# Attention steps in a new order, and three places for the output products

## What was changed

The steps get a new order. `qk` only writes scores; the exponential is a step of its own (`exp`), and in the sample tile the scores beyond the first bank are as well (`qk2`). The combination (`comb`) and the division (`div`) are steps, too. In tiles with more than one group of transposes the second map's exponential stands behind the first group, the maximum of the next unit's first map ahead of the combination, and in the sample tile pieces of the next unit's scores between the groups. Transposes of maps that need no combination wait for the exponential instead of for the reciprocal. The output products have three places: tiles at positions 1 and 3 of the order take banks 4 and 5, the last one banks 0 and 1, the others banks 2 and 3 as before; the score slot of narrow tiles moves from bank 4 to bank 1 for this. Tiles 1 and 2 deal out 2 instead of 3 product steps per unit, the transposes of a finished tile's outputs come at the head of the unit after, and at the end of the layer `rows` of all tiles left stand behind the last transposes.

```diff
@@ -87,8 +87,10 @@
 
 
 FIRST_PROJ = 3
-QUOTA = {0: 3, 1: 3, 2: 3, 3: 3, 4: 2, 5: 2, 6: 1}
+QUOTA = {0: 3, 1: 2, 2: 2, 3: 3, 4: 2, 5: 2, 6: 1}
 YTR = 2
+NARROW_MIX = (1, 3)
+NARROW_END = 7
 LAST_ROWS = [("tm", "cv", 3), ("tm", "cv", 4)]
 
 
@@ -118,6 +120,16 @@
 def proj_steps(t):
 
     return KT if t == SAMPLE else 2 * KT
+
+
+def mix_place(n):
+
+    return 1 if n in NARROW_MIX else 2 if n == NT - 1 else 0
+
+
+def same_place(n):
+
+    return [m for m in range(n) if mix_place(m) == mix_place(n)]
 
 
@@ -127,9 +139,15 @@
     waiting = []
     finish = []
     hold = [FIRST[ORDER.index(SAMPLE) + 1] + FIRST_PROJ]
-
-    def qk(i):
-        return [("qk", i, m) for m in range(maps_of(i))]
+    begun = [0]
+
+    def scores(i):
+
+        if not begun[0] <= i < len(units):
+            return []
+        begun[0] = i + 1
+        return [[("qk", i, m)] + ([("qk2", i, m)] if units[i][0] == SAMPLE else []) + [("exp", i, m)]
+                for m in range(maps_of(i))]
 
     def take(i, most):
 
@@ -140,36 +158,53 @@
             most -= 1
             if q == proj_steps(ORDER[n]) - 1:
                 new.append(("square", n))
-                finish.append(n)
-                hold[0] = i + 2
+                late = 2 if mix_place(n + 1) == mix_place(n) else 1
+                finish.append((i + 1, n))
+                if late == 2:
+                    hold[0] = i + 2
         return new
 
-    steps += qk(0) + LAST_ROWS
+    steps += sum(scores(0), []) + LAST_ROWS
     for i, (t, kind, h) in enumerate(units):
         nk = -(-width(t) // P)
         groups = [("tr", i, g) for g in range(-(-nk // 4))]
-        nxt = qk(i + 1) if i + 1 < len(units) else []
-        rows_now = [("rows", finish.pop(0))] if finish else []
+        rows_now = [("rows", finish.pop(0)[1])] if finish and finish[0][0] <= i else []
         quota = QUOTA.get(t, 0)
         pv = [("pv", i - 1)] if i else []
-        steps += nxt[:1]
+        div = [("div", i - 1)] if i else []
+        n = NTH[i]
+        ytr = []
+        if i - FIRST[n] == YTR + 1 and n:
+            ytr = [("ytr", n - 1)]
+            waiting += [(n - 1, q) for q in range(proj_steps(ORDER[n - 1]))]
+        nxt = scores(i + 1)
+        one, two = (nxt + [[], []])[:2]
+        own = [("comb", i)]
+        plain = t == SAMPLE or kind == "B"
         if len(groups) == 1:
-            steps += take(i, 1) + pv + rows_now + nxt[1:] + take(i, quota - 1) + groups
+            head = one[:-1] + ytr + one[-1:] + own if plain else own + one[:-1] + ytr + one[-1:]
+            steps += head + take(i, 1) + pv + rows_now + two + take(i, quota - 1) + groups + div
+        elif t == SAMPLE:
+            ahead = []
+            if i + 2 < len(units) and maps_of(i + 1) == maps_of(i + 2) == 1:
+                ahead = scores(i + 2)[0]
+            steps += one[:-1] + ytr + one[-1:] + own + rows_now + two[:-1]
+            if ahead and len(ahead) == 3:
+                steps += groups[:1] + ahead[:1] + groups[1:2] + ahead[1:2] + groups[2:] + pv + ahead[2:] + div
+            elif ahead:
+                steps += groups[:1] + ahead[:1] + groups[1:2] + pv + groups[2:] + ahead[1:] + div
+            else:
+                steps += groups[:1] + two[-1:] + pv + groups[1:] + div
         else:
-            steps += rows_now + nxt[1:] + take(i, 1) + groups[:1] + take(i, quota - 1) + pv + groups[1:]
-        n = NTH[i]
-        if i - FIRST[n] == YTR and n:
-            steps.append(("ytr", n - 1))
-            waiting += [(n - 1, q) for q in range(proj_steps(ORDER[n - 1]))]
+            steps += one[:-1] + ytr + one[-1:] + own + rows_now + two[:-1]
+            steps += take(i, 1) + groups[:1] + two[-1:] + take(i, quota - 1) + pv + div + groups[1:]
     last = len(units)
     hold[0] = last
-    steps.append(("pv", last - 1))
-    steps += [("rows", n) for n in finish]
+    steps += [("pv", last - 1), ("div", last - 1)]
     while waiting:
         hold[0] = last
-        new = take(last, 2 * KT)
-        steps += new + ([("rows", new[-1][1])] if new[-1][0] == "square" else [])
-    steps.append(("ytr", NT - 1))
+        steps += take(last, 2 * KT)
+    steps += [("ytr", NT - 1)] + [("rows", n) for _, n in finish]
     waiting += [(NT - 1, q) for q in range(proj_steps(ORDER[-1]))]
     hold[0] = last
@@ -391,7 +429,8 @@
         tbank = ps[:, 6 * BANK:7 * BANK]
         obank = ps[:, 7 * BANK:7 * BANK + 2 * DC]
 
-        mixb = ps[:, 2 * BANK:4 * BANK].rearrange("p (s b) -> p s b", s=2)
+        banks = ps[:, :].rearrange("p (s b) -> p s b", b=BANK)
+        mixbs = [banks[:, 2:4, :], banks[:, 4:6, :], banks[:, 0:2, :]]
 
         SEMS = []
@@ -582,12 +621,12 @@
             d = [den[0:r, (f + m) % 4:(f + m) % 4 + 1] for m in range(2)]
             rr = [rden[0:r, 2 * (i % 2) + m:2 * (i % 2) + m + 1] for m in range(2)]
             if kind == "B":
-                vec.reciprocal(rr[0], d[0]).then_inc(comb_ready, 1)
+                link(vec.reciprocal(rr[0], d[0]))
                 return
             if t == SAMPLE:
                 link(vec.reciprocal(rr[0], d[0]))
                 r1 = rr[0][NSA:P, :]
-                vec.tensor_tensor(r1, r1, nlam[NSA:P, :], ALU.mult).then_inc(comb_ready, 1)
+                link(vec.tensor_tensor(r1, r1, nlam[NSA:P, :], ALU.mult))
                 return
             vec.reciprocal(rr[0], d[0])
@@ -1130,7 +1169,7 @@
                     act.wait_ge(sel_ready, len(SCORED))
                     nmap = 0
                     for s in STEPS:
-                        if s[0] == "qk":
+                        if s[0] == "exp":
                             i, m = s[1], s[2]
                             r, w = P, width(ATT[i][0])
                             c = nmap % 4
@@ -1138,9 +1177,9 @@
                             if i >= 2:
                                 last = TJOB[("tr", i - 2, groups_of(i - 2) - 1)]
                                 act.wait_ge(t_filled, last + 1)
-                            ins = nc.scalar.activation(ex[2 * (i % 2) + m][0:r, 0:w], on_slot(s, w, r), ACT.Exp,
+                            ins = nc.scalar.activation(ex[2 * (i % 2) + m][0:r, 0:w], on_slot(("qk", i, m), w, r), ACT.Exp,
                                                        bias=negm[0:r, c:c + 1], accum_out=den[0:r, c:c + 1])
-                            drains(ins, s)
+                            drains(ins, ("qk", i, m))
                             nmap += 1
                         elif s[0] == "tm":
@@ -1442,12 +1482,11 @@
                     first = {i: MAPS.index(("qk", i, 0)) for i in range(len(ATT))}
                     nmap = 0
                     for s in STEPS:
-                        if s[0] == "qk":
+                        if s[0] == ("qk2" if s[0] != "qk" or ATT[s[1]][0] == SAMPLE else "qk"):
+                            s = ("qk",) + s[1:]
                             i, m = s[1], s[2]
                             r, w = P, width(ATT[i][0])
                             c = nmap % 4
-                            if m == 0 and i >= 1:
-                                combine(dve, link, i - 1, first[i - 1])
                             wait_filled(dve, s)
                             if nmap >= 4:
                                 wait_drained(dve, MAPS[nmap - 4])
@@ -1455,18 +1494,16 @@
                                .then_inc(negm_ready, 1)
                             nmap += 1
                         elif s[0] == "tr":
-                            i, g = s[1], s[2]
-                            if g == 0 and i == len(ATT) - 1:
-                                combine(dve, link, i, first[i])
-                            if ATT[i][1] == "B":
-                                evac_pT(dve, vec.tensor_copy, i, g)
-                            if g == 0 and i >= 1:
-                                divide(dve, i - 1, link)
-                        elif s[0] == "pv" and s[1] == len(ATT) - 1:
+                            if ATT[s[1]][1] == "B":
+                                evac_pT(dve, vec.tensor_copy, s[1], s[2])
+                        elif s[0] == "comb":
+                            combine(dve, link, s[1], first[s[1]])
+                        elif s[0] == "div":
                             divide(dve, s[1], link)
                         elif s[0] == "rows":
                             n = s[1]
                             r = rows(ORDER[n])
+                            mixb = mixbs[mix_place(n)]
                             dve.wait_ge(rso_ready, n + 1)
                             if n == 0:
@@ -1660,15 +1697,23 @@
                     nqk = 0
                     seen_sample = False
                     for s in STEPS:
-                        if s[0] == "qk":
+                        if s[0] in ("qk", "qk2"):
                             i, m = s[1], s[2]
                             t, kind, h = ATT[i]
                             r, w = P, width(t)
                             if t == SAMPLE and not seen_sample:
```

(40 more changed lines are left out.)

## What the kernel has to compute

```python
# B heads: the keys chosen by an index score, softmax over them, 4 heads of 64
s = jnp.einsum('bqhd,bqkhd->bqhk', q, k_sel).astype(jnp.float32) * (B_HEAD_DIM ** -0.5)
p = jax.nn.softmax(s, axis=-1)
y_b = jnp.einsum('bqhk,bqkhd->bqhd', p, v_sel)
# C heads: the difference of two softmax maps, 4 heads, then a norm per head
p = jax.nn.softmax(jnp.where(mask, jnp.einsum('bqhid,bkhid->bhiqk', q, k) * (C_HALF ** -0.5), -jnp.inf))
o = jnp.einsum('bhqk,bkhe->bqhe', p[:, :, 0] - lam * p[:, :, 1], v)
y_c = rmsnorm(o, subln) * (1.0 - lam_init)
# output
mix = jnp.einsum('ble,ed->bld', jnp.concatenate([y_a, y_b, y_c], axis=-1), w_out)
x = x + rmsnorm(mix, norm_post)
```

## Baseline

| | before |
|---|---|
| median time of 3 runs | 1716.8 us |
| time of the profiled execution | 1713.17 us |
| span of the profiled execution | 1711.4 us |
| PE (TensorE matmul) busy | 1579.6 us (92%) |
| DVE (VectorE) busy | 1130.6 us (66%) |
| ACT (ScalarE) busy | 626.8 us (37%) |
| POOL (GpSimd) busy | 425.3 us (25%) |
| one maximum on VectorE (L1454, 204 of them) | 784 ns in the mean |
| granted TensorE clock, mean | 0.973 of full speed |
| PE busy in 480 to 840 us (attention of the first layer), nine slices of 40 us | 36.7, 33.3, 36.1, 34.8, 37.7, 36.5, 38.4, 37.9, 35.2 us |
| granted clock in the same nine slices | 0.96, 0.87, 0.91, 0.97, 0.94, 0.91, 1.00, 1.00, 0.95 |

### Profiler output for the unedited kernel

The page is one execution under the profiler, slowest core; times in us unless marked ns, Lnnn a source line. Parts: engine busy times, 40 slices in busy tenths (PEclk is TensorE's granted clock), DMA queues, the critical chain, the costliest instruction groups (busy, mean ns, idle before and its releaser), DMA issues. The chain is left out here.

```text
span 1711.4 us, 21022 instructions
## 1 busy us (share of the span) xinstructions
PE 1579.6 (92%) x7276; PEld 1083.2 (63%) x7298; DVE 1130.6 (66%) x2456; ACT 626.8 (37%) x1227; POOL 425.3 (25%) x540
## 2 busy tenths in 40 slices
PE   6999999999988889999859999999999888899996
PEld 3566566688876755567435665666888667555663
DVE  3478999948963655465134789999589646545550
ACT  2285520228143333333022756202280433333330
POOL 2001621520020344342120016205200213444411
PEclk9999999999998999999979999999999999999999
DMA  5100001321050311110151000013210503111101
GB/s 175 53 25 25 25 25 50 100 76 35 1 185 4 113 38 58 40 38 32 49 187 53 25 25 25 25 50 99 65 47 0 183 6 117 42 52 37 51 24 56
DMA packets 39177, 99.19 MB, mean 58 GB/s; under 512 B 8672, under 2 KB 27616, under 8 KB 34720
## 3 DMA queue, kind: packets, MB, share of 16 engines
q1 hardware_dynamic: 39072, 97.85, 17.3%
HBM read 66.84 MB, written 18.14 MB: 50 GB/s over the span
## 5 line engine op out<-in xcount | busy, mean ns | idle before, releaser
L1551 PE MATMUL ps<-r_xn,r_w 128*128 128x384 f32 (+1 forms) x1728 | 555.3, 473 | 12.3 <-DVE r_xn L1218 7.5
L1551 PEld LDWEIGHTS ps<-r_xn,r_w 128*128 128x128 f32 x1728 | 326.0, 191 | 195.7 <-issue 18.5
L1319 DVE TENSOR_SCALAR_CACHE_REDUCE r_ix<-r_sc,smi 128x768 bf16<-128x768 f32 (+6 forms) x380 | 342.0, 962 | 2.2
L1141 ACT ACTIVATE r_sc<-ps,sm 128x1024 f32<-128x1024 f32 (+8 forms) x204 | 155.7, 764 | 346.4 <-DVE sm L1454 339.2
L1454 DVE TENSOR_REDUCE sm<-ps 128x1 f32<-128x1024 f32 (+8 forms) x204 | 157.2, 784 | 121.8 <-PE ps L1699 52.1
L1627 PE MATMUL ps<-r_w,r_xn 128*128 128x256 f32 x1024 | 223.4, 380 | 0.0
L1627 PEld LDWEIGHTS ps<-r_w,r_xn 128*128 128x128 f32 x1024 | 193.9, 190 | 27.3 <-issue 1.0
L1736 PEld LDWEIGHTS ps<-r_vg,r_w 128*128 128x128 f32 (+1 forms) x1176 | 149.9, 194 | 52.9 <-issue 25.4
L1736 PE MATMUL ps<-r_vg,r_w 128*128 128x64 f32 (+1 forms) x1176 | 151.9, 274 | 6.3 <-DVE r_w L613 3.0
L1717 PE MATMUL ps<-ident,r_sc 128*128 128x128 f32 (+1 forms) x684 | 118.0, 282 | 39.1 <-ACT r_w L570 28.1
L1775 PE MATMUL ps<-r_xn,r_ag 128*128 128x512 f32 x256 | 137.5, 644 | 14.4 <-DVE r_res L1481 11.4
(11 more groups left out here) (244 smaller groups left out, 2068.5 us busy)
## 6 DMA issues: line engine op xcount, KB each, us to landing
r_w<-w_in SPq DMA_DIRECT2D x28, 1024.0 KB, 4.9
r_xn<-w_out SPq DMA_DIRECT2D x2, 4096.0 KB, 13.5
y<-r_res SPq DMA_DIRECT2D x16, 512.0 KB, 2.9
r_vg<-x SPq DMA_DIRECT2D x8, 512.0 KB, 9.9
r_xn<-ckT SPq DMA_DIRECT2D x2, 2048.0 KB, 8.3
r_xn<-vcache SPq DMA_DIRECT2D x2, 2048.0 KB, 13.8
o_v<-r_vg SPq DMA_DIRECT2D x4, 1024.0 KB, 11.1
r_sc<-x SPq DMA_DIRECT2D x8, 512.0 KB, 4.9
```

What stands on the lines that cost most here:

```text
L1141: ins = nc.scalar.activation(ex[2 * (i % 2) + m][0:r, 0:w], on_slot(s, w, r), ACT.Exp, bias=negm[0:r, c:c + 1], accum_out=den[0:r, c:c + 1])
L1319: ins = vec.tensor_scalar(unsel[t][0:rows(t), :], sc[t][0:rows(t), :], b, None, op, ALU.add, accum_out=cnt[0:rows(t), c:c + 1])
L1551: ins = nc.tensor.matmul(on_ring(key, cn), w[:, k, P * s:P * (s + 1)], xnT[:, k, c0:c0 + cn], start=(k == 0), stop=(k == KT - 1))
```

## A guess before measuring

TensorE was taken to bound the attention, leaving its idle time and clock to win. Gains of 16 us less 3 us cost make 13 us per layer, 26 us in two: 1716.8 - 26 = 1691 us, range 1670 to 1710.

## Measured

Run time went up by 0.89%.

The changed kernel took 1734.24 us (median of 5, 1715.7 to 1735.53), against 1716.8 us for the kernel before in the same comparison (median of 5, 1710.59 to 1719.81). The ratio is 1.0089, with a 95% interval of 1.0058 to 1.0119: slower by 0.9%.

What follows compares the result with a forecast made beforehand.

Steps and rivals of the forecast that it cites:

- 0.2 us each would cost 3 us per layer: Tiles of two transpose groups: the next map's maximum ahead of the combination costs 0.2 us in some 16 units.
- a little clock back: Sample and first tiles: fewer gaps return some granted clock, an estimated 2 us per layer.
- The strongest way to the other side: Late combinations hold transposes back 1.1 us in all 16 units, 18 us per layer against 16 won: 1721 us; slower 0.10.
- The end of a layer: Last token tile's products: a third place removes their wait and slow run, 3.07 + 2.98 = 6.1 us per layer.
- The other waits of products for a drained place: Output products elsewhere, including ahead of the sample tile's: waits of 2.6 and 1.4 us mostly go, 3 us won per layer.
- the 5 us forecast as won back: Second group of transposes: of 11.0 us waiting for ScalarE's copies and 4.7 us for VectorE's, 5 us return per layer.
- the whole term: Cost of the combination behind the next maximum in tiles of two transpose groups: 3 us per layer.
- The whole of the gains: All savings in a layer's attention before the cost of late combinations: 16 us per layer.

## Looking back

### Why the prediction was wrong

**The main cause.** The changed kernel lets VectorE take the next unit's first maximum ahead of the combination of the present one, in C heads of the wide tiles. This order costs 56 us: with that order alone put into the kernel before, the time rose from 1719.0 to 1775.1 us, and with it alone taken out of the changed kernel, the combination first again, it fell from 1733.5 to 1677.8 us, which is 41 us under the kernel before. The rest of the change won those 41 us, and the sum of both is the loss that was measured.

**The step that failed: "0.2 us each would cost 3 us per layer".** The prediction saw that the next maximum would run ahead of the combination, and put it at 0.2 us in each of some 16 units. Measured were 23.2 us in 16 places in 480 to 850 us of the first layer, 1.45 us each, where it had been 0.7 us in all. The error was to take a near-zero wait before (0.7 us) for room. The timeline of before has the room: in a unit of tile 7 the combination ended at 488.45 and the transposes began at 489.09, so 0.64 us were free, and the maximum put in front takes 1.22 us. (The 0.78 us per maximum and 0.95 us per combination that the prediction went by are means over wide and narrow tiles; in tile 7 they are 1.22 and 1.28 us.) More is lost than that difference, since the maximum can't start when VectorE is free: it needs scores that TensorE writes just ahead of those transposes. Before, the combination ran under these scores; after, it starts at 490.79, 1.7 us behind the end of the next unit's first map (489.05). From 489.05 to the transposes it is 3.17 us: 1.22 us of maximum, 0.5 us of small operations, 1.28 us of combination and some 0.2 us between them; only the scores of a second map (1.06 us) cover part of it. That gives idle gaps of 2.11 us, and of 3.17 us where the next unit has one map.

**The second half of that step: the clock.** The prediction expected fewer gaps and a little clock back. The late combination alone lengthened TensorE's busy time by 29.4 us beside 35.0 us of idle time, at a mean granted clock of 0.955 against 0.973. A price that counts only the waits is too low by nearly half. The Trainium skill, "TensorE: Matmul & The Clock Gate", Part 1, says that "the default state is throttled, and activity releases the throttle"; the traces agree in direction: in 480 to 600 us the granted clock was 0.83 with the late combination alone (TensorE busy for 96.5 of 120 us), 0.91 before (106.1 us), and 1.00 with the combination first and the rest of the change (107.3 us). The busy time of a stretch does not fix it, though: the changed kernel, in its profiled execution of 1715.7 us, had 0.91 at 101.5 us.

**The side that was named.** The strongest way to the other side was this very mechanism, at 1.1 us per unit and 1721 us. The mechanism was right, its size too small (1.45 us, and no clock in it), and its weight in the forecast far too low: 0.10 for slower. The measured 1734.24 us lie outside 1670 to 1710 us.

**What held.** The end of a layer, forecast at 6.1 us per layer, gave 9.65 - 5.0 = 4.6 us in the first: the third place for the last tile's products took the wait and the half clock away, and a wait of 1.35 us for the copy of transposed outputs, which the forecast put at nothing, stayed. The other waits of products for a drained place (forecast to go mostly) went. Waits for ScalarE's copies fell from 11.0 to 2.5 us in the changed kernel (480 to 850 us); part of that is only because the combination is waited for instead, for with the combination first they are 6.2 us, close to the 5 us forecast as won back. Over the whole attention of both layers that kernel waited 12.4 us for these copies (6.2 + 6.2) against 28.1 us before (13.6 + 14.5). It still waited 11.0 us for the combination (4.8 + 6.2) against 1.4 us before: in the timeline the copy ahead of the second exponential makes the combination late there too. That is 9.6 us more, where the whole term was forecast at 6 us, and for another reason. The whole of the gains was forecast at 16 us per layer, 32 us in two, and the kernel with the combination first was 41.2 us quicker than the kernel before. Of the 37.2 us between their profiled spans, 21.3 us are idle time of TensorE and 15.9 us busy time, at a clock of 0.983 against 0.973. How these split among places, copies and score pieces in the sample tile was not measured by runs of their own.

### What to carry to other kernels

Before an operation is put ahead of another on an in-order engine, read from the timeline two times: how long the second had been done when its consumer began, and when the input of the first is there. If that input comes from the consumer's own engine, just ahead of the consumer, everything behind it starts late, however little waiting the kernel showed before. "When the matmul engine is idle waiting for other engines to finish their work, optimize those engines that are blocking the critical path to keep the matmul engine going", says the Trainium skill, "Perfetto Trace Analysis", Optimization Strategies; here the wait that cost most, for the combination, was hardly in the trace before (0.7 us in 480 to 850 us): the new order made it. A change of several parts should be measured in parts: here 41 us won were hidden behind 56 us lost.

### What the hardware showed

One and the same program spread by 20.5 us over 15 executions (the kernel before by 16.8 us over 18), and the clock carries the spread. Of 15 executions of the changed kernel three took 1715.7, 1718.53 and 1725.95 us, at mean granted clocks of 0.975, 0.973 and 0.969; the other twelve took 1729.5 to 1736.2 us at 0.962 to 0.967. Two of them were profiled: idle time of TensorE 140.3 and 140.6 us, waits for the combination 25.3 and 25.5 us in the second layer, busy time 1573.6 and 1588.5 us. So gaps of the same sum cost 15 us more or less, by the clock. The difference lies in the attention: TensorE was busy for 448.2 and 448.5 us of the first 470 us, but in 480 to 600 us the granted clock was 0.91 and 0.86, and in 1340 to 1460 us 0.93 and 0.86. The Trainium skill, "TensorE: Matmul & The Clock Gate", Part 1, calls the ramp at the start of a kernel "run-variable"; here the middle of the kernel varied, by 14.9 us of busy time between the two profiles. What decides which it is in an execution was not found out.
